# A weight tile's twelve products in three rounds over four PSUM banks, each round with its own wait

## The edit

Before, TensorE waited at a tile's head for the low weights and the low operand and then did the three products of block 0, of block 1, and so on. Now it waits there for the high weights and the high operand, does the high products of all four blocks, waits for the low operand, does the four products with it, waits for the low weights, and does the last four. The products and the order within a bank are the same. The waits for a free bank stay with the first product into it. In attention and beside the linear attention, where the head of a tile had no wait for the operand, the wait for the low operand is now made within the tile.

```diff
-    def tile_products(g, n, slot, t, taken=None, left=None):
+    def tile_products(g, n, slot, t, low, taken=None, left=None):
+        operand_low = KT * g["operand"] + g["tile0"] + t + 1
...
-            for j in range((w + P - 1) // P):
-                m = min(P, w - j * P)
+            blocks = [(j, min(P, w - j * P)) for j in range((w + P - 1) // P)]
+            for j, m in blocks:
                 if left:
                     left(j)
...
                 if j == 3 and taken is not None:
                     pe.wait_ge(sem("part_taken"), taken)
-                dst = ps[0:m, bank + j, 0:tok]
                 cols = slice(j * P, j * P + m)
-                mm(dst, hi[:, cols], B.op_hi[:, k, 0:tok], start=first, stop=False)
-                mm(dst, hi[:, cols], B.op_lo[:, k, 0:tok], start=False, stop=False)
-                last = mm(dst, lo[:, cols], B.op_hi[:, k, 0:tok], start=False, stop=last_t)
+                mm(ps[0:m, bank + j, 0:tok], hi[:, cols], B.op_hi[:, k, 0:tok], start=first, stop=False)
+            pe.wait_ge(sem("op_tile"), operand_low)
+            for j, m in blocks:
+                mm(ps[0:m, bank + j, 0:tok], hi[:, j * P:j * P + m], B.op_lo[:, k, 0:tok], start=False, stop=False)
+            pe.wait_ge(sem("lo_done"), low)
+            for j, m in blocks:
+                last = mm(ps[0:m, bank + j, 0:tok], lo[:, j * P:j * P + m], B.op_hi[:, k, 0:tok],
+                          start=False, stop=last_t)
         else:
...             (the other layout in the same way)

     def group(n, r=None):
...
-            pe.wait_ge(sem("lo_done"), c(g["kc"] + t + 1, 32))
-            pe.wait_ge(sem("op_tile"), KT * g["operand"] + g["tile0"] + t + 1)
-            tile_products(g, n, (g["kc"] + t) % RING, t, taken if t == 0 else None).then_inc(sem("w_used"), 1)
+            pe.wait_ge(sem("hi_done"), c(g["kc"] + t + 1, 32))
+            pe.wait_ge(sem("op_high"), KT * g["operand"] + g["tile0"] + t + 1)
+            tile_products(g, n, (g["kc"] + t) % RING, t, c(g["kc"] + t + 1, 32),
+                          taken if t == 0 else None).then_inc(sem("w_used"), 1)
...
     # attention_tensor
-        pe.wait_ge(sem("lo_done"), kc + s + 1)
+        pe.wait_ge(sem("hi_done"), kc + s + 1)
...
     # gla_tensor
-                pe.wait_ge(sem("lo_done"), i * 32 + (kc + used + 1))
+                pe.wait_ge(sem("hi_done"), i * 32 + (kc + used + 1))
```

More of the change, by code:

```diff
@@ L1211, in tile_products @@
                     pe.wait_ge(sem("part_taken"), taken)
-                dst = ps[:, bank + j, :]
                 rows = slice(j * P, j * P + P)
-                mm(dst, B.op_hi[:, k, rows], hi, start=first, stop=False)
-                mm(dst, B.op_lo[:, k, rows], hi, start=False, stop=False)
-                last = mm(dst, B.op_hi[:, k, rows], lo, start=False, stop=last_t)
+                mm(ps[:, bank + j, :], B.op_hi[:, k, rows], hi, start=first, stop=False)
+            pe.wait_ge(sem("op_tile"), operand_low)
+            for j in range(g["tok"] // P):
+                mm(ps[:, bank + j, :], B.op_lo[:, k, j * P:j * P + P], hi, start=False, stop=False)
+            pe.wait_ge(sem("lo_done"), low)
+            for j in range(g["tok"] // P):
+                last = mm(ps[:, bank + j, :], B.op_hi[:, k, j * P:j * P + P], lo, start=False, stop=last_t)
         return last
@@ L1432, in tile @@
         turn, t = divmod(s, KT)
-        pe.wait_ge(sem("lo_done"), kc + s + 1)
+        pe.wait_ge(sem("hi_done"), kc + s + 1)
         def left(bank):
             pe.wait_ge(sem("gate_left"), 4 * turn + bank + 1)
-        tile_products(GROUPS[FIRST["ua"] + turn], 0, (kc + s) % RING, t, left=left if t == 0 else None)\
+        tile_products(GROUPS[FIRST["ua"] + turn], 0, (kc + s) % RING, t, kc + s + 1, left=left if t == 0 else None)\
             .then_inc(sem("w_used"), 1)
@@ L1548, in tiles @@
                 g = GROUPS[FIRST["beside"] + k]
-                pe.wait_ge(sem("lo_done"), i * 32 + (kc + used + 1))
+                pe.wait_ge(sem("hi_done"), i * 32 + (kc + used + 1))
                 def left(bank):
                     pe.wait_ge(sem("beside_left"), i * 8 + (4 * k + bank + 1))
-                tile_products(g, 0, (kc + used) % RING, t, left=left if t == 0 else None).then_inc(sem("w_used"), 1)
+                tile_products(g, 0, (kc + used) % RING, t, i * 32 + (kc + used + 1), left=left if t == 0 else None)\
+                    .then_inc(sem("w_used"), 1)
                 used += 1
```

## What the kernel has to compute

```python
def first_block(x, c, ...):                     # D_MODEL 2048, D_IN 7184
    mod = silu(c) @ w_ada + b_ada
    h = rms_norm(x, norm_g) * (1 + scale) + shift
    z = h @ w_in
    u_a, v_a, g_a, q_b, k_b, v_b, g_b, f_b = jnp.split(z, pts, axis=-1)
    y_a = chunked_spatial_gating(gelu(u_a), gelu(v_a), ...) * silu(g_a)
    y_b = forgetting_attention(q_b, k_b, v_b, f_b, b_f) * silu(g_b)
    y = concatenate([y_a, y_b]) @ w_out
    return rms_norm(x + gate * y, final_g)

def second_block(x, c, ctx, ...):               # two layers
    # layer 0: u = x * (1 + sc) + sh; states of the context from uc @ w_in_e[:, :2080]
    #          y = even_mixer(u @ w_in_e, states): linear attention (4 heads), convolution, @ w_out_e
    # layer 1: y = odd_mixer(u @ w_in_o): pooling, @ w_pool, gate, @ w_out_o
    # each: x = layer_norm(alpha * x + gt * y)
```

## The kernel as it stood

| quantity | before |
|---|---|
| median of three runs | 3048.36 us |
| the profiled execution's own time | 3045.83 us |
| its span in the profile | 3044.0 us |
| mean granted TensorE clock | 0.966 |
| TensorE busy (matmul) | 2862.3 us, 94% |
| VectorE busy | 1770.0 us, 58% |
| ScalarE busy | 1029.1 us, 34% |
| TensorE's share of the chain that ended last | 82% |
| the three product lines 1205, 1206, 1207 | 2928 products each |
| lines 1214, 1215, 1216 (the other layout) | 384 products each |

### One profiled run, no edit

How to read it: one execution, slowest core, us unless ns; L and a number is a source line. 1 busy time by engine, 2 the same in 40 slices (tenths; PEclk the granted TensorE clock), 3 DMA queues, 4 the chain that set the end, 5 groups by cost and what they waited for, 6 DMA issues and landing times.

```text
span 3044.0 us, 35463 instructions
## 1 busy us (share of the span) xinstructions
PE 2862.3 (94%) x12511; PEld 2235.0 (73%) x12511; DVE 1770.0 (58%) x2715; ACT 1029.1 (34%) x1597; POOL 15.8 (1%) x26
## 2 busy tenths in 40 slices
PE   6999998999999979599999999999999899999996
PEld 3468886777788757378877686776878688888885
DVE  6855765555687555264427474664686777425444
ACT  3032222343332254332233444353332352224324
POOL 0000000000000000000000000000000000000000
PEclk9999999999999979789999999999999999999998
DMA  9966552222456347165532222222756465333332
GB/s 344 333 220 198 193 169 66 70 70 70 149 198 204 138 139 256 53 221 192 188 97 84 76 90 69 83 76 69 245 202 219 138 207 185 116 97 97 122 111 76
DMA packets 227468, 451.25 MB, mean 148 GB/s; under 512 B 23800, under 2 KB 29386, under 8 KB 223100
## 3 DMA queue, kind: packets, MB, share of 16 engines
q1 hardware_dynamic: 224516, 440.80, 43.8%
q0 software_dynamic: 2304, 8.39, 0.8%
q10 hardware_dynamic: 504, 0.17, 0.0%
HBM read 422.01 MB, written 27.30 MB: 148 GB/s over the span
## 4 chain that ended last, share of the span: by engine, by line
PE 82%; DVE 7%; ACT 4%; issue 3%; DMA 2%; DVEq 2%; ACTq 1%; SPq 1%; PEldq 0%; PEld 0%
PE ps L1205 20%; PE ps L1207 20%; PE ps L1206 20%; PE ps L1309 4%; PE ps L1214 3%; PE ps L1216 3%; PE ps L1215 3%; PE ps L1586 2%; PE ps L1181 1%; PE ps L1464 1%; PE ps L1455 1%; PE ps L1617 1%; PE ps L1620 1%; DVE acc L1667 1%; DMA arena<-in_w_ada 1%
## 5 line engine op out<-in xcount | busy, mean ns | idle before, releaser
L1205 PE MATMUL ps<-op_hi,w_hi 128*128 128x512 f32 (+2 forms) x2928 | 1174.0, 401 | 51.1 <-DVE op_lo L1751 13.9
L1207 PE MATMUL ps<-op_hi,w_lo 128*128 128x512 f32 (+2 forms) x2928 | 1151.2, 393 | 0.0
L1206 PE MATMUL ps<-op_lo,w_hi 128*128 128x512 f32 (+2 forms) x2928 | 1150.8, 393 | 0.0
L1644 DVE TENSOR_TENSOR w_lo<-w_raw,w_hi 128x512 fp32r<-128x512 f32 (+2 forms) x672 | 442.8, 662 | 619.3 <-ACT w_hi L665 333.9
L1205 PEld LDWEIGHTS ps<-op_hi,w_hi 128*128 128x128 f32 (+1 forms) x2928 | 558.1, 191 | 187.9 <-issue 25.8
L1207 PEld LDWEIGHTS ps<-op_hi,w_lo 128*128 128x128 f32 (+1 forms) x2928 | 557.4, 190 | 120.1
L1206 PEld LDWEIGHTS ps<-op_lo,w_hi 128*128 128x128 f32 (+1 forms) x2928 | 558.9, 191 | 113.2 <-issue 2.4
L665 ACT ACTIVATE w_hi<-w_raw 128x512 fp32r<-128x512 f32 x384 | 242.0, 632 | 733.8 <-PE ps L1207 562.6
L1667 DVE SCALAR_TENSOR_TENSOR acc<-a_raw,vec,acc 128x512 f32<-128x512 f32 x525 | 381.4, 745 | 14.3 <-DMA a_raw<-in_w_ada 14.0
L640 ACT ACTIVATE w_hi<-w_raw 128x512 fp32r<-128x512 f32 (+2 forms) x320 | 184.8, 581 | 501.1 <-PE ps L1207 444.8
L1214 PE MATMUL ps<-w_hi,op_hi 128*128 128x512 f32 x384 | 152.4, 397 | 13.0 <-DVE w_lo L1644 12.8
(11 more groups left out here) (253 smaller groups left out, 2287.5 us busy)
## 6 DMA issues: line engine op xcount, KB each, us to landing
a_raw<-in_w_ada SPq DMA_DIRECT2D x216, 512.0 KB, 4.0
w_raw<-in_w_in_e SPq DMA_DIRECT2D x160, 512.0 KB, 4.7
w_raw<-in_w_in SPq DMA_DIRECT2D x96, 512.0 KB, 4.8
arena<-in_w_ada SPq DMA_DIRECT2D x72, 512.0 KB, 7.0
w_raw<-in_w_in_o SPq DMA_DIRECT2D x64, 512.0 KB, 4.3
w_raw<-in_w_out SPq DMA_DIRECT2D x32, 512.0 KB, 4.8
w_raw<-in_w_out_e SPq DMA_DIRECT2D x32, 512.0 KB, 5.0
w_raw<-in_w_out_o SPq DMA_DIRECT2D x32, 512.0 KB, 3.7
```

Of the source, the lines that this page charges most:

```text
L1205: mm(dst, hi[:, cols], B.op_hi[:, k, 0:tok], start=first, stop=False)
L1206: mm(dst, hi[:, cols], B.op_lo[:, k, 0:tok], start=False, stop=False)
L1207: last = mm(dst, lo[:, cols], B.op_hi[:, k, 0:tok], start=False, stop=last_t)
L1644: V.tensor_tensor(B.w_lo[:, c % RING, 0:width], B.w_raw[:, c // 2 % RAW, c % 2, 0:width], B.w_hi[:, c % RING, 0:width].bitcast(f32), ALU.s ...
```

## On the chip

Change in run time: -0.43%.

The kernel after took 3036.84 us (median of five runs, 3030.80 to 3038.61); the kernel before took 3048.77 us in the same comparison (five runs, 3048.26 to 3050.36). The ratio is 0.9957 with a 95% interval of 0.9943 to 0.9972, so the change makes the kernel 0.3% to 0.6% faster: 13.1 us by the ratio, 11.9 us by the two medians. The profiled execution of the kernel after took 3035.59 us, with a span of 3033.8 us, 10.2 us shorter than before.

A forecast was written before the change was run, and what follows sets the result against it. The prediction took TensorE, busy 94% of the span, to bound the kernel. Of 25 us of shorter waits it kept six tenths, 15 us, less 3 us for banks: 12 us less, so 3036 us, range 3021 to 3049.

The forecast's parts named there:

- The main cause: TensorE's idle time ahead of a tile's first product: low operand needed 0.9 us later, low weights 1.8 us later.
- The steady state is untouched: Tiles of twelve products, 2.72 us: only reordered, nothing expected, two more satisfied waits hidden as the first two are.
- The feared 25 ns in each tile: Two waits inside about 830 tiles cost TensorE's queue 21 us, giving 3057 us; chance of slower 0.10.
- The waits that can be won: Ahead of first products: some 19 us at line 1205, about 3 at 1214, some 3 for low operand; together 25 us.
- What is lost again: VectorE and attention or decay work beside the tiles set the next wait in places; six tenths kept, 15 us.
- closer waits for banks: Bank 3 asked for 1.4 us sooner; four hand-overs in attention, eight beside the linear attention; costs 3 us.

## Looking back

### Why the prediction was right in its number, and which of its steps were not

**The main cause, that the high products now run while the low weights are still being made, holds.** With the low weights' wait moved to the third round and the operand's left at the head, the kernel took 3036.88 us against 3047.25 us before, 10.4 us less (interval 6.7 to 14.0); with the operand's wait moved alone it took 3046.97 us, and with the new order of products and the old waits 3044.50 us, neither clear of the kernel before. The idle time ahead of the weight products fell from 64.1 to 51.0 us in the change as made. The prediction was 3036 us and the measured time is 3036.84 us, but that closeness is luck: it comes from terms that missed in opposite directions. The waits that were won are half of those predicted, and a smaller share of them was lost again.

**The steady state is untouched: right.** The prediction read 2.72 us per tile of twelve products with no seam for the waits at its head, and expected none for the waits within. After the change the period is 2.72 us and the rounds start 0.90 to 0.91 us apart. The feared 25 ns in each tile for these waits, 21 us in all, does not exist: from the end of layer 1's first group to the last product the kernel before, the kernel after and the four variants of it all take 526.0 us, whether they make two waits in a tile or four, and whether the products go block by block or in rounds.

**The waits that can be won were taken at twice their size.** The prediction said that a wait shrinks by the products that TensorE can do ahead of it, 0.9 us for the operand and 1.8 us for the weights, and counted 25 us (for the operand's two waits it took up to 1.8 us each, though its own figure for them was 0.9). The other limit was left out: TensorE can't start before the high half exists, and where the raw data is late, both halves are. Then only the time of one subtraction on VectorE, 0.7 us, lies between them. The timeline of the kernel after at the start of layer 1 shows it:

```profile
2414.72 0.63 ACT L812 ACTIVATE op_hi<-arena 128x512 fp32r<-128x512 f32 x1
...
2415.40 0.69 DVE L1763 TENSOR_TENSOR op_lo<-arena,op_hi 128x512 fp32r<-128x512 f32 x1
...
2415.49 2.04 PE L1207 MATMUL ps<-op_hi,w_hi 128*128 128x512 f32 x4 [8.19 <-ACT op_hi L812]
```

ScalarE ends the high operand at 2415.35, TensorE starts at 2415.49, and VectorE ends the low one at 2416.09. The wait is 8.19 us where it was 8.94. The same holds at the wait for the context weights (11.48 us before, 10.75 after). By group: the twelve waits of 11.1 us beside the linear attention lost 10.1 us; the fourteen of 10.6 us elsewhere lost nothing in total (1.9 us still for low weights, 5.0 now for high weights, 3.8 now for the low operand); the context product's 12.8 us became 10.7 + 1.4, 0.7 us less; the operand's 13.9 us became 8.2 + 4.3, 1.4 us less. That is 12.1 us and with the smaller waits 13.1 us, against 25: the sum of the waits is the term of the prediction that was mis-sized.

Ten of the fourteen, 6.4 us of the 10.6, were hardly to be had. Ahead of layer 0 stands a group of 128 columns, in which a tile has a single block and so a round is one product. VectorE sets its pace at 1.92 us a tile, and TensorE's 0.28 us waits there stayed, with another name.

**What is lost again was taken too large, and its place was right.** The prediction kept six tenths, since VectorE and the work beside the tiles would set the next wait in places. Up to the last of the weight products TensorE's other waits rose from 93.5 to 95.4 us, 1.9 us of the 13.1 us won. Nearly all of the loss is at the linear attention, where they rose from 8.9 to 14.1 us: half of the 10.1 us won there came back. The product that opens a head waited 6.3 us in four heads and now waits 12.3 us. Its timeline in the kernel after:

```profile
1738.16 1.20 DVE L2338 TENSOR_TENSOR_SCAN arena<-const,arena 128x512 f32<-128x512 f32 x1
...
1739.52 0.17 DVE L2341 COPY small<-arena 128x8 f32<-128x8 f32 x1
...
1739.74 3.57 PE L1585 MATMUL ps<-arena 128*128 128x128 f32 x16 [2.38 <-DVE small L2341]
```

A chain of steps on ScalarE and of scans on VectorE runs into this product. TensorE's wait for low weights in the tile before it (1.30 us at 1738.47 in the kernel before) stood in the shadow of that chain, and taking it away lets TensorE arrive sooner and wait longer. What stays are the two other waits of a head, 1.13 us and 0.29 us of idle time, for which TensorE itself sets what comes next. By start times they are worth 1.43 and 0.6 us in each head, and 0.46 us of that goes to the closer waits for banks (below), so about 6.3 us in four heads. In the groups with the chain 1.8 us of it is lost, and the stretch beside the linear attention is 4.46 us shorter. The timeline at the first of these waits in the kernel after:

```profile
1646.17 1.07 PE L1207 MATMUL ps<-op_hi,w_hi 128*128 128x512 f32 x4
1646.26 1.89 DVE L2324 TENSOR_TENSOR w_lo<-w_raw,w_hi 128x512 fp32r<-128x512 f32 x3
...
1647.07 1.07 PE L1210 MATMUL ps<-op_lo,w_hi 128*128 128x512 f32 x4
...
1647.98 1.07 PE L1213 MATMUL ps<-op_hi,w_lo 128*128 128x512 f32 x4
```

VectorE makes three low tiles in a row from 1646.26 on, so the first is ready at about 1646.9. TensorE has started at 1646.17 and asks for it at 1647.98, 1.1 us after it is there. With one block's worth of products in front (the kernel with the waits moved and the blocks kept, 3040.86 us, 6.1 us less than before) it still idled 0.67 us here: that is the share of the rounds.

There is a second place. At the first output group behind the linear attention a wait of 1.17 us for low weights became one of 2.28 us for high weights: ScalarE makes them only after a step of 2.29 us on VectorE, which did not move up as far as TensorE had, and 1.1 us of the lead went there.

**The closer waits for banks do cost something, and 3 us was near it.** ScalarE empties an attention bank in 0.60 us before and after:

```profile
L1032 ACT ACTIVATE arena<-ps x16: 591/600/617, 551.3 to 778.3; 128x512 f32<-128x512 f32 x16
```

Block by block TensorE asked for the banks three products apart, 0.68 us, which is more than ScalarE needs for one. In rounds it asks for them one product apart, 0.23 us, and so it waits for ScalarE between them. The timeline of the kernel after at a hand-over beside the linear attention, where line 1105 empties the banks (a median of 0.60 us each) and PEld is TensorE's weight load:

```profile
1642.87 1.63 PE L1207 MATMUL ps<-op_hi,w_hi 128*128 128x512 f32 x4
...
1643.51 0.19 PEld L1207 LDWEIGHTS ps<-op_hi,w_hi 128*128 128x128 f32 x1 [0.30 <-ACT a_raw L1105]
...
1643.99 0.19 PEld L1207 LDWEIGHTS ps<-op_hi,w_hi 128*128 128x128 f32 x1 [0.30 <-ACT a_raw L1105]
...
1644.33 1.09 PE L1210 MATMUL ps<-op_lo,w_hi 128*128 128x512 f32 x4
```

From its first product's start to its last one's, this tile takes 3.07 us, where it took 2.61. The same 0.46 us is lost at the second hand-over of each of the four heads, and 0.08 us at the first one of three heads, together 2.1 us. All the kernels in rounds show it; the one with the products block by block takes 2.61 us. In attention the first tile is 0.7 us longer at three hand-overs (3.31 us for 2.60), but there the lead, down from 1.53 to 0.8 us, is 1.5 us again by the end of each group, because attention's own chain sets the pace (TensorE's waits for line 1024 fell from 5.9 to 4.3 us). The profile counts this time as TensorE's busy time and not as a wait, since a product's modelled end reaches over the next one's start.

So the sum as predicted was 25 times 0.6 less 3, 12 us. In the profiled executions, up to the last product, it is 13.1 us of waits less, 1.9 us of other waits more, and 1.1 us more busy time, 10.1 us. The busy time holds 4.2 us of longer first tiles at the banks and, against it, 2.8 us at two places where TensorE ran sooner at its higher clock level (see the end), so 2.8 of the 10.1 us are not shorter waits. By the medians the whole is 11.9 us.

### What to carry to other kernels

Where a kernel splits an operand into a high and a low part on different engines, let each product wait for what it reads, and put the products that need only the first part ahead of all blocks: the waits alone gave 6.1 us and with the rounds' spare work it was about 12. For the size of it take, at each wait, the smallest of three: the wait, the work that can go ahead of it, and the time between the arrival of the first and of the last input. Count also what the new order asks for sooner: here it is the free banks, at 0.46 us for each of four hand-overs. Then look whether the engine that is freed meets a chain of other engines next; a wait in the shadow of such a chain gives nothing.

### What the runs showed of the hardware

- A wait on a semaphore that has already been reached costs TensorE nothing that shows: four in place of two per tile leave 2.72 us for twelve products, and 526.0 us for the last 2304. Twelve products of 512 columns in 2.72 us are 227 ns each at the higher clock level (2.4 GHz). The Trainium skill ("TensorE: Matmul & The Clock Gate", section "Wait — 56ns, not 53.3ns?") gives 215.7 ns from start to start for 512 columns when warm; here it is 11 ns more, whether the products stay in a bank or go round four, and the measurement decides.
- In the kernel before, TensorE's clock was granted at 0.81 from 184 to 190 us, after it had idled 2.23 us at the start of the first full group, and the first tile took 4.42 us instead of 2.8:

```profile
184.00:190.00 6.00, 3.77 (x13) 2.61 (x12) 2.52 (x5) 2.98 (x5) 0.00 (x0) 0.81 1.03 386
```

  In the kernel with the order alone changed it had idled 3.27 us at the same place, and the clock stayed:

```profile
184.00:190.00 6.00, 2.83 (x13) 2.36 (x14) 3.62 (x6) 3.99 (x7) 0.00 (x0) 1.00 0.99 348
```

  (columns: stretch, length, busy time and count of TensorE, its weight loads, VectorE, ScalarE and GpSimd, the granted clock, DMA share, GB/s). In the kernel after it also stayed at 1.00 after 1.52 us idle. So about 1.6 of the 2.5 us won at that place in the profiled execution are the clock's. The length of the idle time does not sort the cases: with the waits moved and the blocks kept TensorE idled 3.30 us and the clock fell (0.90, then 0.82 from 190 to 196 us). It fell in both kernels that go block by block and stayed in all four that go in rounds, one trace each; whether the order has a part in it is open.
- At the start of layer 1 TensorE has idled over 8 us and begins at the lower level (1.2 GHz). The first 24 products take 8.3 us in the kernel before and 7.1 us in the kernel after. With rounds and the operand's wait behind the first round it is 7.1 us in both traces, in the other four 8.3 to 8.4 us. The cause is not shown; the 1.2 us are part of the 1.9 us won in that group, of which the shorter wait is 0.75.
- The same kernel before spread over 9 us in 28 runs on one chip (3043.17 to 3052.51), as much as the gain. Single traces wander by as much: in the kernel with the operand late 4.3 us were already lost when it came to the linear attention, with no cause found; that execution was the slowest of eleven, and the median is that of before. Differences by stretch are safe only where they repeat in several traces, as the 4.5 us beside the linear attention do, in the kernel after and in the one with the weights alone late.
